# Forming the Strassen-like weight sums earlier in the FFN of a decoder trunk

## What was changed

The sum t2 is written in place over b11 and no longer into the buffer `SUMS` that holds t1, and t4 reads it from there, so t2 no longer waits until t1 has been split. The raw buffer of b11 is therefore given back after t4 and no longer after t2. In the unit ahead of a pair, VectorE forms t1, t3, t2 and splits t1 and t2 before the gate sum, and splits b21 and forms t4 before the up sum; ScalarE's splits move to match. In the pair both engines split q+5 (the down chunk) before the first bank's copy or sum, and VectorE splits q+9 and q+10 before its later sums.

```diff
-            if what in ("t1", "t2", "t4"):
+            if what in ("t1", "t4"):
                 uses.append((what, no, j, SUMS, None))
...
-            elif what == "t3":
-                uses.append((what, no, j, *places["b12"]))
+            elif what in ("t2", "t3"):
+                uses.append((what, no, j, *places["b11" if what == "t2" else "b12"]))
...
-                users.append(("form", len(FORMS) * p + (3 if load == "b11" else 4)) if load in ("b11", "b21") else
+                users.append(("form", len(FORMS) * (p + 1)) if load in ("b11", "b21") else
...
 # ScalarE, own_step_of
+                    if ahead and not after:
+                        split_to(g + 5)
                     act.wait_ge(top_used, plain + 1)
                     nc.scalar.activation(gate_rest, own_bank(0)[:, :, T:2 * T], ACT.Copy).then_inc(gate_rest_ready, 1)
-                    split_to(g + (3 if after else 4))
+                    split_to(g + (3 if after else 6 if ahead else 4))
...
                     if after:
-                        split_to(g + (6 if s < UNITS - 1 else 5))
+                        split_to(g + 6)
...
                     if not after:
-                        split_to(g + (6 if ahead else 5))
+                        split_to(g + (7 if ahead else 5))
...
-                    if after or ahead:
+                    if after:
                         split_to(g + 7)
 # ScalarE, pair_step
+                    split_to(q + 5)
                     copied(1, 0, first_part)
-                    split_to(q + 5)
+                    split_to(q + 6)
                     copied(2, 3, second_part)
 # VectorE, form
                 elif what == "t2":
                     dve.wait_ge(form_ready, len(FORMS) * p + 2)
-                    dve.wait_ge(lo_ready, q + PAIR_ORDER.index("t1") + 1)
-                    ins = nc.vector.tensor_tensor(raw_at(SUMS), b12, b11, ALU.add)
+                    ins = nc.vector.tensor_tensor(b11, b12, b11, ALU.add)
                 else:
-                    dve.wait_ge(lo_ready, q + PAIR_ORDER.index("t2") + 1)
-                    ins = nc.vector.tensor_tensor(raw_at(SUMS), b21, raw_at(SUMS), ALU.subtract)
+                    dve.wait_ge(form_ready, len(FORMS) * p + 3)
+                    ins = nc.vector.tensor_tensor(raw_at(SUMS), b21, b11, ALU.subtract)
 # VectorE, own_step_of
                     if ahead:
                         form("t1", g + 3)
+                        form("t3", g + 3)
+                        split_to(g + 4)
+                        form("t2", g + 3)
+                        split_to(g + 5)
                     dve.wait_ge(gate_rest_ready, own_u + 1)
                     nc.vector.tensor_tensor(gate_sb, own_bank(0)[:, :, 0:T], gate_rest, ALU.add).then_inc(gate_ready, 1)
+                    split_to(g + (6 if after or ahead else 4))
                     if ahead:
-                        form("t3", g + 3)
-                    split_to(g + (4 if not after else 6 if s < UNITS - 1 else 5))
+                        form("t4", g + 3)
                     dve.wait_ge(up_rest_ready, own_u + 1)
                     nc.vector.tensor_tensor(up_sb, own_bank(1)[:, :, 0:T], up_rest, ALU.add).then_inc(up_ready, 1)
-                    if ahead:
-                        form("t2", g + 3)
...
-                    if not after:
+                    if not after and not ahead:
                         split_to(g + 5)
...
-                    if ahead:
-                        split_to(g + 6)
-                        form("t4", g + 3)
 # VectorE, pair_step
+                    split_to(q + 5)
                     dve.wait_ge(part_copied, 2 * p + 1)
...
-                    split_to(q + 9)
+                    split_to(q + 10)
                     part(6)
...
-                    split_to(q + 10)
```

More of the change, by code:

```diff
@@ L757, in form @@
                 place = {part: USES[q + PAIR_ORDER.index(part)][3] for part in PAIR_ORDER}
-                b11, b12, b21, b22 = (raw_at(place[part]) for part in ("b11", "t3", "b21", "b22"))
+                b11, b12, b21, b22 = (raw_at(place[part]) for part in ("t2", "t3", "b21", "b22"))
                 if what == "t1":
```

## The program it belongs to

```python
D_MODEL, SEQ, DEPTH, D_FF = 1024, 256, 4, 2816
def swiglu(x, w_gate, w_up, w_down):
    return (jax.nn.silu(x @ w_gate) * (x @ w_up)) @ w_down
...
x = x + 0.5 * swiglu(rms_norm(x, norm_g[i, 0]), ffn_w_gate[i, 0], ffn_w_up[i, 0], ffn_w_down[i, 0])
x = x + mix @ w_o[i]          # attention
x = x + 0.5 * swiglu(rms_norm(x, norm_g[i, 2]), ffn_w_gate[i, 1], ffn_w_up[i, 1], ffn_w_down[i, 1])
```

## Baseline

| | before |
|---|---|
| median of 3 runs | 1929.26 us |
| profiled execution | 1928.79 us, span 1927.0 us |
| TensorE matmul busy | 1908.1 us (99%) |
| VectorE busy | 1508.3 us (78%) |
| ScalarE busy | 1048.1 us (54%) |
| GpSimd busy | 41.0 us (2%) |
| VectorE busy in 62 to 112 us (first pair) | 44.20 of 50.00 us |
| TensorE busy in 62 to 112 us | 50.00 of 50.00 us, granted clock 1.00 |
| read from HBM | 346.58 MB, 180 GB/s |

### Profiler output for the unedited kernel

The page is one execution under the profiler, slowest core; times in us unless marked ns, Lnnn a source line. Parts: engine busy times, 40 slices in busy tenths (PEclk is TensorE's granted clock), DMA queues, the critical chain, the costliest instruction groups (busy, mean ns, idle before and its releaser), DMA issues.

```text
span 1927.0 us, 23761 instructions
## 1 busy us (share of the span) xinstructions
PE 1908.1 (99%) x9980; PEld 1633.3 (85%) x9980; DVE 1508.3 (78%) x1403; ACT 1048.1 (54%) x1098; POOL 41.0 (2%) x34
## 2 busy tenths in 40 slices
PE   8999999999999999999999999999999999999998
PEld 7888898888888898788888889988888888988887
DVE  6978656978897778897789875779788987558976
ACT  5555545546555544565555553455556555546553
POOL 0000000000000000100000000000000000000000
PEclk9999999999999999999999999999999999999999
DMA  7555444455544553445554443444555444535443
GB/s 250 220 197 201 172 152 153 178 201 211 185 187 159 213 197 110 177 173 196 218 200 172 177 182 124 173 160 190 197 200 204 168 177 190 200 129 188 183 161 123
DMA packets 49898, 349.17 MB, mean 181 GB/s; under 512 B 6144, under 2 KB 6400, under 8 KB 7936
## 3 DMA queue, kind: packets, MB, share of 16 engines
q1 hardware_dynamic: 49360, 346.54, 48.0%
q10 hardware_dynamic: 432, 1.11, 0.2%
HBM read 346.58 MB, written 1.05 MB: 180 GB/s over the span
## 4 chain that ended last, share of the span: by engine, by line
PE 97%; DVE 2%; issue 0%; DMA 0%; ACT 0%; POOL 0%; POOLq 0%; DVEq 0%; ACTq 0%
PE work L1415 15%; PE work L1284 13%; PE work L1286 13%; PE work L1285 13%; PE acc L1286 10%; PE acc L1284 10%; PE acc L1285 10%; PE work L1413 7%; PE acc L1328 1%; PE work L1418 1%; PE work L1461 1%; PE work L1649 1%; DVE w_lo L750 1%; PE work L1636 1%; DMA x<-x_dram 0%
## 5 line engine op out<-in xcount | busy, mean ns | idle before, releaser
L750 DVE TENSOR_TENSOR w_lo<-raw,w_hi 128x2048 fp32r<-128x2048 f32 x311 | 708.6, 2287 | 75.5 <-ACT w_hi L459 71.8
L459 ACT ACTIVATE w_hi<-raw 128x2048 fp32r<-128x2048 f32 x311 | 586.7, 1908 | 92.5 <-DMA raw<-stream_dram 92.2
L1415 PE MATMUL work<-xn,w_hi 128*128 128x512 f32 x1280 | 449.6, 395 | 0.0
L1284 PE MATMUL acc<-w_hi,m_hi 128*128 128x512 f32 x824 | 325.2, 395 | 0.7 <-DVE m_lo L1058 0.7
L1286 PE MATMUL acc<-w_hi,m_lo 128*128 128x512 f32 x824 | 321.9, 391 | 0.0
L1285 PE MATMUL acc<-w_lo,m_hi 128*128 128x512 f32 x824 | 321.5, 390 | 0.0
L1413 PE MATMUL work<-xn,w_lo 128*128 128x256 f32 x1120 | 317.2, 283 | 0.0
L1415 PEld LDWEIGHTS work<-xn,w_hi 128*128 128x128 f32 x1280 | 234.5, 188 | 41.4
L1413 PEld LDWEIGHTS work<-xn,w_lo 128*128 128x128 f32 x1120 | 211.1, 189 | 7.6
L1286 PEld LDWEIGHTS acc<-w_hi,m_lo 128*128 128x128 f32 x824 | 154.7, 188 | 32.7
L1285 PEld LDWEIGHTS acc<-w_lo,m_hi 128*128 128x128 f32 x824 | 154.9, 188 | 31.2
(11 more groups left out here) (218 smaller groups left out, 2679.5 us busy)
## 6 DMA issues: line engine op xcount, KB each, us to landing
raw<-stream_dram SPq DMA_DIRECT2D x311, 1024.0 KB, 4.8
extra<-stream_dram SPq DMA_DIRECT2D x16, 1024.0 KB, 7.7
x<-x_dram SPq DMA_DIRECT2D x2, 512.0 KB, 8.0
raw<-stream_dram ACTq DMA_DIRECT2D x2, 512.0 KB, 7.7
cst<-consts_dram SPq DMA_DIRECT2D x1, 832.0 KB, 6.7
out_dram<-x SPq DMA_DIRECT2D x3, 256.0 KB, 2.4
final_gain<-final_gain_dram SPq DMA_DIRECT2D x1, 512.0 KB, 7.1
out_dram<-wide SPq DMA_DIRECT2D x1, 256.0 KB, 2.8
```

The lines of the kernel that those rows point to most:

```text
L459: nc.scalar.activation(w_hi[:, c % RING, :], raw_at(place), ACT.Copy).then_inc(hi_ready, 1)
L750: nc.vector.tensor_tensor(w_lo[:, c % RING, :], raw_at(place), w_hi[:, c % RING, :].bitcast(F32), ALU.subtract).then_inc(lo_ready, 1)
L1284: nc.tensor.matmul(dst, a_hi, b_hi, start=start, stop=False, skip_group_check=skip)
L1415: ins = nc.tensor.matmul(halves(bank), hi, xn[:, :, k, :], start=k == 0, stop=k == DT - 1, skip_group_check=True)
```

## Measured

Run time went up by 4.4%.

| | before | after |
|---|---|---|
| median | 1929.03 us (4 runs) | 2014.05 us (4 runs) |
| ratio | | 1.0441, 95% interval 1.042 to 1.0461: slower |
| span of the profiled execution | 1927.0 us | 2010.2 us |
| TensorE busy in 62 to 112 us | 50.00 us | 45.57 us |
| VectorE busy, whole span | 1508.3 us | 1509.1 us |

The median of before is over all four of its runs; the ratio leaves out one disturbed run of it (2362.15 us). The work of each engine is the same; TensorE now waits. The page after: summary of TensorE, chain that ended last by engine, and the load into the raw buffers.

The account below looks back on a forecast made before the run. The prediction took TensorE to bound the kernel; late sums, 8 x (4.2 + 3.3), plus the late copy, 16 x 1.2, gave 79 us, so 2008 us. It took 2004 us, range 1972 to 2026.

Parts of the forecast that it names:

- TensorE bounds the kernel and has no slack: Whole kernel: TensorE carries 97% of the chain that ended last and has no idle time, so lateness cannot be won back.
- From the start of t1 to TensorE's release by the up sum: Before each pair's second quarter: VectorE needs 18.9 to 19.0 us, making TensorE 4.2 us late in first pairs, 3.3 in second.
- The copy behind the late load: After a pair's third quarter: TensorE waits for ScalarE's bank 0 copy, behind the down chunk's split; about 1.2 us per pair.
- A late TensorE may let VectorE start later pairs relatively earlier: In later pairs: VectorE's forms may start relatively earlier against a late TensorE, so 2004 us was taken instead of 2008.
- the sum of 2008: Whole kernel: 8 x (4.2 + 3.3) + 16 x 1.2 = 79 us lost, so 2008 us.
- The strongest way to not slower: Both pairs: loads and ScalarE let forms begin 4 us earlier against TensorE, waits vanish, removed round trip leaves 1928 us.

## Looking back

### Why the prediction was right

The main cause of the 85 us is that TensorE, which before ran without a hole around a pair (50.00 us busy of 50.00), now waits in every pair for VectorE's gate and up sums: 50.9 us of idle time in 32 waits, 59.5 with what each wait costs around it. In the unit ahead of a pair the gate sum was put behind five large VectorE passes and the up sum behind seven, where before it was one and three. A second cause is that the raw buffer of b11 comes free only at t4, so the down chunk loaded into it is late, and ScalarE's copy of bank 0 now stands behind its split (11.9 us of idle time, 15.4 in all).

- *TensorE bounds the kernel and has no slack, so a wait is not won back.* This held. VectorE's busy time did not change (1508.3 and 1509.1 us), and the whole loss is TensorE's idle time: 65.5 us shown in four new waits, 79.5 with what each costs around it.
- *From the start of t1 to TensorE's release by the up sum: 18.9 to 19.0 us, 4.2 us late in a first pair and 3.3 in a second.* Measured 83.95 - 65.12 = 18.8 us, and 4.0 and 3.1 us late beyond what TensorE had already lost. The passes start 2.20 us apart as forecast, and VectorE waited 1.99 us for ScalarE's split of t2. 8 x (4.0 + 3.1) = 57 us of the 83 us between the spans of the profiled executions. The Trainium skill, "VectorE: DVE Perf Modes", in its section on the TRN2 errata, gives (N + 151)/0.96 ns for an fp32 tensor_tensor add, 2291 ns at N = 2048; the trace agrees with 2.28 to 2.29 us.
- *The copy behind the late load, 1.2 us in each of 16 pairs.* It was 0.8 to 1.1 us of idle in 13 pairs, 11.9 us in all and about 15.4 with what surrounds a wait; in the other three the slowed TensorE came later than the copy. The mechanism is as forecast: in the first pair the copy ended 7.2 us after t4, against 7.3. With the order inside the pair put back the kernel took 2003.25 us and this wait was gone.
- *A late TensorE may let VectorE start later pairs relatively earlier; so 2004 was taken instead of the sum of 2008.* This step failed. In the second pair t1 starts 5.46 us later than before, when TensorE is about 5.5 us late: between the two pairs VectorE waits several times for ScalarE (up to 2.2 us), and moves with TensorE. The full sum of 2008 us was the better number; the median was 2014.05 us.
- *What the sum left out.* TensorE waited in 7 of 8 FFNs for the last low part of hidden values, as both engines now split one more chunk ahead of it there (2.7 us of idle, about 4.6 in all); and the clock fell for 3.0 us in each of three pairs (about 4 us). With both, and with the copy at its measured size, the sum comes to 57 + 15 + 5 + 4 = 81 us, against 83 between the spans; the first matmul after each of the 16 waits for the up sum holds up the next by 0.11 us, which is about the other 2.
- *The strongest way to not slower, the forms beginning 4 us earlier,* did not come: t1 of the first pair began at 65.12, against 64.92 us before.

The two causes hide each other. With only the gate and up sums moved forward, the kernel took 2045.83 us: their waits fell to nothing and 74.4 us came up at the copy of bank 0, as t4, the load behind it (4.9 us), ScalarE's split (1.9) and the copy stand in one chain, which moving the sums hardly shortens. With that and the old order inside the pair the kernel took 1962.98 us. With nothing but t2 written in place, all orders as before, it took 2003.82 us, with 46.0 us of waiting for the down chunk. So TensorE never paid for the round trip that the change removes from t2, as it had no wait in a pair before; it does pay for the raw buffer, which is now held until t4. The new orders without t2 in place were not run; that they cost by themselves is read from the waits for the two sums.

### What to carry to other kernels

Where one engine has no idle time, list for every value it waits for how long before the need it is ready, and keep short sums that it needs ahead of long passes that it does not need yet. Working in place freed no time here: it moves the moment at which a buffer can be loaded again, and the load, the split and whatever stands behind the split in an in-order engine move with it. When two delays lie one behind the other, undoing one may show nothing or even harm; undo both before judging either.

### What the runs showed of the hardware

TensorE's clock fell around waits that looked small. With waits of 4.0 to 5.5 us at one place, matmuls ran 0.43 us apart instead of 0.23 in all 16 pairs; with 2.8 to 3.0 us at one place in 14 of 16; with two waits, of 0.7 to 1.7 and of 1.9 us, and 2.8 us of work between them, in 3 of 16 in the profiled execution of one kernel and in 6 of 16 in that of another; with waits of at most 1.3 us in none. With the longest waits the clock fell, in 15 of 16 pairs, while TensorE still waited. In the first pair of the kernel with the sums moved forward TensorE started again at 88.78 us, and the mean granted clock was already down to 0.82 from 80 to 90 us, where the 1.2 us behind the wait alone could not bring it below 0.94. In the changed kernel it fell 0.4 to 1.5 us after TensorE had started again. Matmuls then ran at the lower clock for 2.1 to 5.1 us. By estimate, a wait of 3.0 us, followed by 3.0 us at the lower clock, costs 3.0 + 0.27 + 3.0 x 0.46 = 4.6 us. A wait is not needed for it: in the kernel before, the mean granted clock was 0.83 from 1160 to 1180 us, outside the pairs, with TensorE busy in all 20 us. The Trainium skill, "TensorE: Matmul & The Clock Gate", describes under "HAM oscillation — how this bites in real kernels" a kernel whose TensorE is throttled again at every wait for data. The kernel with the sums moved forward agrees, with the lower clock in all 16 pairs, 74.4 us of waits and about 30 us lost to the clock on top; in the changed kernel it came in 3 of 16 pairs only.
